# GDN input projection: the order of Silu, square, weight halves and head-sum copies on ScalarE

### Which function is being tuned?

```python
q_a, k_a, v_a, z_a, b_a, a_a, q_b, k_b, v_b = jnp.split(x @ w_in, EVEN_SPLITS, axis=-1)
qkv = jax.nn.silu(causal_depthwise_conv(jnp.concatenate([q_a, k_a, v_a], -1), conv_w)).astype(f32)
...
q_a = l2_normalize(q_a.reshape(hk)) * GDN_DK ** -0.5
k_a = l2_normalize(k_a.reshape(hk))
...
def l2_normalize(x):
    return x * lax.rsqrt(jnp.sum(x * x, -1, keepdims=True) + RMS_EPS)
```

### Which lines change?

Silu and square move into a function `activate`, which ScalarE calls for block n-1 in iteration n, behind the high half of that iteration, and once more for block 23 after the loop. The first six sum copies run in iterations 10 to 15 (before: 11 to 16), and all copies in the loop stand ahead of the high half. VectorE waits for the end of its own convolution n-1 before it scales block n into the tile `raw`.

```diff
-            for n in range(24):
-                W.split_high(act, W.ahead("gdn_in", n))
-                if 11 <= n < 17:
-                    read_sum(n - 11)
-                if n >= 19:
-                    read_sum(n - 13)
+            def activate(n):
                 if n < 3 * GDN_HEADS:
                     act.wait_ge(R["conved"], n + 1)
                     nc.scalar.activation(QKVZ[:, n, :], buf[n % 2][:], ACT.Silu).then_inc(R["silu"], 1)
...
                 if n < 2 * GDN_HEADS:
                     act.wait_ge(R["silu"], n + 1)
                     nc.scalar.activation(square[:, n, :], QKVZ[:, n, :], ACT.Square).then_inc(R["squared"], 1)
+
+            for n in range(24):
+                if 10 <= n < 16:
+                    read_sum(n - 10)
+                if n >= 19:
+                    read_sum(n - 13)
+                W.split_high(act, W.ahead("gdn_in", n))
+                if n:
+                    activate(n - 1)
                 if n == 16:
                     head_rstd(0, GDN_HEADS)
+            activate(23)
             read_sum(2 * GDN_HEADS - 1)
...
             for n in range(24):
                 if n < 3 * GDN_HEADS:
+                    if n:
+                        dve.wait_ge(R["conved"], n)
                     scaled_to(raw[:], "gdn_in", n)
                     W.evacuated(dve, "gdn_in", n)
```

### What did one profiled run look like?

One profiled execution on the slowest core, in us unless ns is written; L12 is line 12 of the kernel. 1 busy time (PEld: TensorE's weight loads), 2 busy tenths in 40 slices (PEclk: granted clock), 3 DMA queues, 4 the chain that ended last, 5 costly groups with the idle time before them and its releaser, 6 DMA issues. The chain is left out here.

```text
span 2729.0 us, 31020 instructions
## 1 busy us (share of the span) xinstructions
PE 2521.6 (92%) x12166; PEld 1995.1 (73%) x12166; DVE 1439.8 (53%) x2076; ACT 1023.3 (37%) x1535; POOL 413.1 (15%) x367
## 2 busy tenths in 40 slices
PE   8989888998999999969989989999989988999997
PEld 5667776776788888747778866877767756687775
DVE  5476454544466632554423646677342364667743
ACT  4753335334333222325223544222233465422223
POOL 4545310010100000000034340000030143000002
PEclk9999998999999999989987998999999988899999
DMA  6325123320223333122210021222332201122231
GB/s 209 111 70 157 46 82 104 112 96 29 77 101 102 99 89 97 62 70 79 91 43 13 1 85 56 91 93 91 107 101 91 95 9 54 55 92 93 91 107 58
DMA packets 98032, 225.67 MB, mean 83 GB/s; under 512 B 28249, under 2 KB 44905, under 8 KB 96699
## 3 DMA queue, kind: packets, MB, share of 16 engines
q1 hardware_dynamic: 84776, 206.65, 23.4%
q10 hardware_dynamic: 13112, 17.04, 1.9%
HBM read 215.46 MB, written 13.43 MB: 84 GB/s over the span
## 5 line engine op out<-in xcount | busy, mean ns | idle before, releaser
L236 DVE TENSOR_TENSOR w_low<-w_raw,w_high 128x1024 fp32r<-128x1024 f32 (+2 forms) x337 | 405.8, 1206 | 850.6 <-ACT w_high L226 850.4
L298 PE MATMUL bank<-x_high,w_high 128*128 128x512 f32 x1840 | 744.2, 404 | 37.8 <-DVE x_low L492 20.4
L299 PE MATMUL bank<-x_low,w_high 128*128 128x512 f32 x1840 | 735.0, 399 | 0.0
L300 PE MATMUL bank<-x_high,w_low 128*128 128x512 f32 x1840 | 733.8, 399 | 0.0
L226 ACT ACTIVATE w_high<-w_raw 128x1024 fp32r<-128x1024 f32 (+2 forms) x380 | 386.1, 1019 | 581.7 <-PE bank L300 448.3
L298 PEld LDWEIGHTS bank<-x_high,w_high 128*128 128x128 f32 x1840 | 350.0, 190 | 146.5 <-issue 58.2
L299 PEld LDWEIGHTS bank<-x_low,w_high 128*128 128x128 f32 x1840 | 350.0, 190 | 87.9 <-issue 5.1
L300 PEld LDWEIGHTS bank<-x_high,w_low 128*128 128x128 f32 x1840 | 349.5, 190 | 83.4
L298 PE MATMUL bank<-f_high,w_high 128*128 128x512 f32 x528 | 209.8, 397 | 0.9 <-DVE w_low L236 0.9
L299 PE MATMUL bank<-f_low,w_high 128*128 128x512 f32 x528 | 209.2, 396 | 0.0
L300 PE MATMUL bank<-f_high,w_low 128*128 128x512 f32 x528 | 208.5, 395 | 0.0
(11 more groups left out here) (626 smaller groups left out, 3608.7 us busy)
## 6 DMA issues: line engine op xcount, KB each, us to landing
w_raw<-in_ffn_in_dram SPq DMA_DIRECT2D x132, 512.0 KB, 3.2
w_raw<-in_ffn_out_dram SPq DMA_DIRECT2D x48, 512.0 KB, 3.5
w_raw<-in_gdn_in_dram SPq DMA_DIRECT2D x24, 512.0 KB, 3.2
w_raw<-in_mix_in_dram SPq DMA_DIRECT2D x22, 512.0 KB, 4.4
w_raw<-in_ffn_out_dram SPq DMA_DIRECT2D x24, 384.0 KB, 3.1
w_raw<-in_swa_qk_dram SPq DMA_DIRECT2D x12, 512.0 KB, 3.2
bias_rows<-bias_row ACTq DMA_DIRECT2D x4, 1280.0 KB, 14.1
w_raw<-in_mix_gate_a_dram SPq DMA_DIRECT2D x8, 512.0 KB, 3.2
```

Of the source, the lines that this page charges most:

```text
L236: (on or self.nc.vector).tensor_tensor(self.low[c % SPLIT][:, 0:w], self.raw[c % RAW][:, 0:w], self.high[c % SPLIT][:, 0:w].bitcast(F32), ...
L298: nc.tensor.matmul(out, wh, high[:, k, :], start=first + at == 0, stop=False)
L299: nc.tensor.matmul(out, wh, low[:, k, :], start=False, stop=False)
L300: last = nc.tensor.matmul(out, wl, high[:, k, :], start=False, stop=first + at == depth - 1)
```

### What were the times without the change?

| what | before |
|---|---|
| median of 3 runs (lowest to highest) | 2733.44 us (2733.40 to 2737.92) |
| profiled execution: time, span of its trace | 2730.76 us, 2729.0 us |
| span, busy: TensorE, VectorE, ScalarE | 2521.6, 1439.8, 1023.3 us |
| 1110 to 1150 us: TensorE busy of 40 us, granted clock | 36.28 us, 1.00 |
| 1150 to 1195 us: TensorE busy of 45 us, granted clock | 22.91 us, 0.77 |
| 1195 to 1230 us: TensorE busy of 35 us, granted clock | 29.65 us, 1.00 |
| 1230 to 1280 us: TensorE busy of 50 us, granted clock | 47.17 us, 1.00 |
| 1280 to 1330 us: TensorE busy of 50 us, granted clock | 50.00 us, 1.00 |
| VectorE, mean of one: scaling (line 3550), first tap (line 721) | 684 ns, 487 ns |
| ScalarE, mean of one: Silu (line 3447), square (line 3453) | 631 ns, 631 ns |
| ScalarE, reciprocal roots: Ln, Exp, each of three table loads | 2862, 2770, 1283 ns |
| two successive starts of the first tap (blocks 0 and 1) | 1111.81, 1118.83 us |
| two successive starts of a sum copy in the middle | 1205.32, 1213.81 us |

### What was expected?

TensorE was taken to set the pace, so only its standing still counts: waits of 29.6 + 4.4 = 34.0 us plus about 1.4 us of slow matmuls, 35.4 of 2733.4 us. Forecast 2698 us, range 2693 to 2706.

### Did it help?

New time over old: 0.9838, so faster.

| | median | runs | lowest to highest |
|---|---|---|---|
| before | 2735.68 us | 4 | 2733.40 to 2737.92 us |
| after | 2691.06 us | 4 | 2689.89 to 2693.34 us |

The ratio is 0.9838, 95% interval 0.9821 to 0.9855: 44.6 us less between the medians. The profiled execution of the changed kernel took 2689.89 us, with a span of 2688.1 us, 40.9 us less than the span before.

The account below looks back on a forecast made before the run.

Parts of the forecast that it names:

- Where the time was lost: In the projection, TensorE stands still 29.6 us in five waits for head-sum copies and 4.4 us in six for low halves.
- VectorE back to back at about 4.8 us a block: In the projection, VectorE's low halves no longer wait in turns of 7.0 us; about 4.8 us, under TensorE's 5.6.
- The copy of sum 0 comes in time: At the third sum: copy one iteration sooner, needing convolution 8 (about 1153 us); TensorE ends block 11 at about 1160.
- The reciprocal roots make no new wait: After block 16 they hold ScalarE for about 10 us, less than the lead of the low halves; no new wait expected.
- The sum of 35.4 us: TensorE's loss in the projection: 34.0 us of waits and about 1.4 us of slow matmuls, if everything goes.
- the slow matmuls behind the long wait: After the 21.4 us wait at the third sum, slow sum matmuls and first matmuls behind it: about 1.4 us more.
- What follows moves up whole: Behind the projection: what follows is bound by TensorE and moves up by the whole gain, 35.4 us if everything goes.

### Why the prediction had the direction and missed the size

The main cause of the faster kernel: ScalarE no longer applies Silu and square of the newest block ahead of the next high half of the weights, so VectorE no longer waits its turn, and the halves and the copies of head sums are ready before TensorE needs them. The projection went from 158.3 to 120.5 us, 37.8 us less. With the late Silu alone it took 128.5 us (29.8 less); with the sooner copies alone 153.6 us (4.7 less); on top of the late Silu the copies are worth 8.0 us.

The mechanism and the direction were right. Two steps failed, both in size: the sum of what TensorE loses (35.4 us forecast, 37.8 measured), and the step that everything behind the projection moves up whole, which put the change of that part at nothing (the medians moved 6.8 us more than the projection). The second put the time below the range.

- *Where the time was lost* was right. Before, TensorE stood still for 34.0 us: 29.6 for copies of head sums (21.4 of it at the third sum) and 4.4 for low halves. After, no wait of TensorE is left in the projection.
- *VectorE back to back at about 4.8 us a block* was right: 4.74 us, where it had been 7.0, and under TensorE's 5.6.
- *The copy of sum 0 comes in time* was right: Silu of block 8 started at 1152.7 us (forecast for its convolution: 1153), the copy at 1153.9, and TensorE was at the third sum at 1160.5 (forecast: 1160), without a wait.
- *The reciprocal roots make no new wait* was right in the changed kernel. With the copies moved alone they did: TensorE then waited 8.49 us behind them.
- *The sum of 35.4 us* was the first term that was mis-sized; the projection gave 37.8. It took the waits at their recorded length. A recorded wait begins at the modelled end of the matmul before it, 0.39 us behind that matmul's start, but an undisturbed matmul or sum starts 0.23 us behind it. Two rows of TensorE in the kernel before show it:

```profile
1195.40 0.39 PE L300 MATMUL bank<-x_high,w_low 128*128 128x512 f32 x1
1197.57 1.10 PE L3374 MATMUL bank<-squares,ones 128*128 128x512 f32 x2 [1.78 <-ACT head_rs L3437]
```

The sum recorded as waiting 1.78 us stood 2.17 us behind the last matmul's start, where 0.23 is the rule: 1.94 us lost. With the first operations behind a wait included, four waits recorded as 7.1 us cost 8.0, or 0.22 each more. The waits for low halves are alike: one recorded as 1.18 us has starts 1.57 and 0.31 us apart around it, where 0.23 twice is the rule, and so cost 1.41. Eleven waits make 2.4 us; 34.0 + 2.4 + 1.4 for the slow matmuls behind the long wait is 37.8.

- *What follows moves up whole, and the range of 2693 to 2706 us* was the second. With the sum put right, 2733.44 - 37.8 would have been 2695.6 us, inside the range; the four runs had a median of 2691.06, 4.6 us lower. The medians differ by 44.6 us, 6.8 more than the projection gave. In the two traces 3.2 us of that lie behind the projection, where the same instructions took 1448.4 to 1455.3 us in eight traces; the range left too little room for that below. How much of the 6.8 us belongs to the change stays open. With 162 more matmuls (overwritten results), 37.8 us, added behind the projection, the changed kernel came out at 0.9994 (0.9984 to 1.0004) of the kernel before: by that interval it is between 4.4 us faster and 1.1 us slower, so with the later stages at their old time the change is not worth 6.8 us beyond the projection. What those stages gain by starting sooner would not show there. Medians of the kernel before scatter by 4.4 us: they were 2735.68, 2733.74 and 2731.28 us in comparisons of 4, 12 and 23 runs, and single runs from 2724.92 to 2740.89 us.
- The stretch of 1144 us that ends the kernel did move up whole in this pair of traces (1144.5 us before, 1144.3 after), but took 1141.5 to 1142.0 us in three others. Between it and the projection, stages with the same instructions differed by up to 7.7 us in this pair, the longer one each time with the lower granted clock; why the clock differs there from one execution to the next stays open.

### What carries over to other kernels?

When two engines feed a third in turns, look for the wait in program order that ties the next feed to the newest result, and put the use of that result one step later, behind the feed; that was worth 29.8 of 37.8 us here. Moving only the instruction that the third engine was seen to wait for moved the wait (21.4 us became 13.5 and 8.5) and gave 4.7 us. Count a wait on TensorE from the usual start-to-start distance, not from the modelled end, and allow the range the scatter that repeated runs of the old kernel show.

### What did the hardware show that was not expected?

The same instructions took different times with the granted clock, far from the change. The 871 matmuls of the window and first recurrence stages took 121.3 us at a mean granted clock of 0.82 and 113.6 us at 0.88; 105 matmuls ahead of them (groups of 256 columns) took 14.0 us at 1.00 before (1354.0 to 1368.0) and 16.9 us at 0.80 after (1316.3 to 1333.2).

After TensorE had stood still for 21.4, 13.5 or 8.5 us, the next pair of sums took 2.05 us, and after 1.78 us or without a wait 1.10 and 1.02 us: the long idle times left it at the lower of its two levels, 1.2 GHz instead of 2.4. The granted clock was 0.53 in the 3 us behind the wait of 21.4 us (1187.7 to 1190.7), 0.51 and 0.50 in the 4 to 5 us behind those of 13.5 and 8.5, and 1.00 around a wait of 1.78 (1195.4 to 1200). The Trainium skill (TensorE: Matmul & The Clock Gate, section "What's actually happening") has the half rate as the state of an idle TensorE, released by activity, and says that the number of slow matmuls changes from run to run of one kernel. The pair of 2.05 us against 1.02 agrees with the first. Whether the scatter of 6.9 us behind the projection comes from the second, no run here shows: none traced one kernel twice.
